# Hybrid decoder layer: norm products, chunk states and transposed tiles in another order

**Profiler page.** One profiled execution on the slowest core, in us unless ns is written; L12 is line 12 of the kernel. 1 busy time (PEld: TensorE's weight loads), 2 busy tenths in 40 slices (PEclk: granted clock), 3 DMA queues, 4 the chain that ended last, 5 costly groups with the idle time before them and its releaser, 6 DMA issues.

```text
span 1336.4 us, 20813 instructions; the slowest of 8 cores (1324.8 to 1336.4 us)
## 1 busy us (share of the span) xinstructions
PE 1188.9 (89%) x7528; PEld 614.6 (46%) x7528; DVE 687.6 (51%) x978; ACT 419.7 (31%) x543; POOL 367.9 (28%) x369
## 2 busy tenths in 40 slices
PE   5798989898789955799999997999999999999994
PEld 4553464635365533534444443444444444444442
DVE  6877839495777468732254534463422241143223
ACT  5571242423452235632224150422121121112111
POOL 4105636342454223121216161311110020020002
PEclk9899989898999955799999998999999999999997
DMA  9846969694938961697226229465264154226011
GB/s 164 174 133 151 124 133 130 96 140 92 126 49 121 122 231 48 200 228 244 101 97 228 85 95 315 157 208 202 79 217 148 45 196 167 95 79 236 1 26 69
DMA packets 45523, 185.59 MB, mean 139 GB/s; under 512 B 5520, under 2 KB 16528, under 8 KB 34960
## 3 DMA queue, kind: packets, MB, share of 16 engines
q0 software_dynamic: 14848, 66.62, 28.7%
q1 hardware_dynamic: 30576, 117.64, 26.7%
HBM read 193.73 MB, written 58.70 MB: 189 GB/s over the span
## 4 chain that ended last, share of the span: by engine, by line
PE 78%; DVE 8%; issue 5%; ACT 4%; DMA 3%; POOL 0%; DVEq 0%; ACTq 0%; POOLq 0%; SPq 0%
PE ps L1092 23%; PE ps L1111 12%; PE ps L804 9%; PE ps L1021 8%; PE ps L850 6%; PE ps L1061 4%; PE ps L818 3%; PE ps L905 2%; PE ps L1036 2%; PE ps L1031 2%; DMA xin<-x 2%; PE ps L836 2%; PE ps L1006 2%; DVE BM L414 1%; DMA XJ<-x 1%
## 5 line engine op out<-in xcount | busy, mean ns | idle before, releaser
L1092 PE MATMUL ps<-xT,WF 128*128 128x512 bf16 x1408 | 308.3, 382 | 0.2
L1092 PEld LDWEIGHTS ps<-xT,WF 128*128 128x128 bf16 x1408 | 138.3, 98 | 168.9 <-issue 5.7
L804 PE MATMUL ps<-xT,WB 128*128 128x512 bf16 x768 | 183.3, 386 | 8.5 <-DVE RC L345 5.3
L717 DVE TENSOR_TENSOR AT<-ps,SG 128x512 bf16<-128x512 f32 x88 | 60.8, 691 | 213.0 <-PE ps L1092 201.8
L1111 PE MATMUL ps<-Wdn,AT 128*128 128x512 bf16 x704 | 154.3, 382 | 4.5 <-DVE AT L717 3.4
L1414 POOL TENSOR_SCALAR_AFFINE_SELECT PB<-PB 128x512 bf16<-128x512 bf16 x150 | 106.8, 731 | 149.1 <-ACT PB L1151 149.1
L1474 POOL TENSOR_TENSOR PRE<-PRE,LN 128x1024 f32<-128x1024 f32 x16 | 37.5, 2344 | 362.1 <-DVE PRE L702 362.1
L1310 ACT ACTIVATE SG<-ps 128x512 f32<-128x512 f32 x88 | 52.5, 597 | 223.6 <-PE ps L1092 218.2
L1151 ACT ACTIVATE PB<-ps 128x1024 bf16<-128x1024 f32 (+1 forms) x96 | 80.0, 833 | 131.7 <-PE ps L818 130.7
L1021 PE MATMUL ps<-xT,WG 128*128 128x512 bf16 x512 | 115.7, 379 | 0.0
L804 PEld LDWEIGHTS ps<-xT,WB 128*128 128x128 bf16 x768 | 71.4, 99 | 90.7 <-issue 20.3
(11 more groups left out here) (165 smaller groups left out, 1459.0 us busy)
## 6 DMA issues: line engine op xcount, KB each, us to landing
WF<-ffb SPq DMA_DIRECT2D x44, 1024.0 KB, 6.5
WG<-gtb SPq DMA_DIRECT2D x24, 512.0 KB, 3.5
ffb<-w_ff POOLq DMA_DIRECT2D x11, 1024.0 KB, 40.2
XJ<-x POOLq DMA_DIRECT2D x16, 512.0 KB, 3.7
hscr<-HT POOLq DMA_DIRECT2D x16, 512.0 KB, 3.2
XJ<-hscr SPq DMA_DIRECT2D x16, 512.0 KB, 4.1
out<-PRE POOLq DMA_DIRECT2D x16, 512.0 KB, 3.4
WB<-w_qkv POOLq DMA_DIRECT2D x5, 1536.0 KB, 13.3
```

What stands on the lines that cost most here:

```text
L717: e.tensor_tensor(out=AT[:, f, :], in0=PS[1 + 2 * (f % 2)], in1=SG[:], op=ALU.mult).then_inc(v_at, 1)
L804: ins = e.matmul(PS[bank], lhsT=WB[it % 2][:, kt, off:off + 128], rhs=xT[:, kt, tc * 512:(tc + 1) * 512], start=(kt == 0), stop=(kt == NKT ...
L1092: ins = e.matmul(PS[2 * (f % 2) + which], lhsT=WF[kk % NWS][:, kt, which, (f % 2) * 128:(f % 2) * 128 + 128], rhs=xT[:, kt, qt * 512:(qt + ...
```

**Timings so far.**

- time, median of 3 runs: 1340.34 us (1338.84 to 1341.05)
- profiled execution: 1337.93 us, span of its slowest core 1336.4 us
- spans of the eight cores: 1324.8 to 1336.4 us
- TensorE busy: 1188.9 us (89%)
- VectorE busy: 687.6 us (51%)
- ScalarE busy: 419.7 us (31%)
- GpSimd busy: 367.9 us (28%)
- chain that ended last: PE 78%, DVE 8%, issue 5%, ACT 4%, DMA 3%

**Task.**

```python
q, k, v, u, gate_logits = split(x @ w_in)            # per token
q, k = rope(q), rope(k)
for g, (window, dilation) in enumerate(((128, 1), (512, 4), (2048, 16))):
    o_g, lse_g = dilated_causal_attention(q[g], k[g], v[g], window, dilation)
attn  = sum_g softmax_g(lse_g) * o_g                 # = sum of numerators / sum of denominators
y_ssm = GLU(gelu(Re(C h) + D u))                     # h: diagonal complex scan over time
mixed = sig(gate0) * (attn @ w_attn_br) + sig(gate1) * (y_ssm @ w_ssm_br)
h = layer_norm(alpha * x + mixed @ w_out)
x = layer_norm(alpha * h + (silu(h @ Wg) * (h @ Wu)) @ Wd)
```

**Patch.**

- `norm_mul` of VectorE goes from before `states_out` and `states_scan` of a step to behind them; in the last pass it is now in the step of its `norm_exp`, and the sixth product comes from the end of the scan into step 15. In the fourth pass the Ln and Exp of six of the eight products come one step later.
- `chunk_states` of TensorE goes in front of the scores of the next block.
- The four transposed tiles of a chunk go to banks 4 to 7 rather than to banks 4 and 5 in turn. The third and fourth wait for the residual additions that read banks 6 and 7, the chunk for the copies of the chunk before, and the output projection into banks 6 and 7 (`mix_proj`) for the copies out of them.

```diff
 # VectorE, a step of the attention
                 phases_step(e, it, bi)
-                for m in NORM_MUL.get((it, bi), ()):
-                    norm_mul(e, it // 5, m)
...
                 if h is not None:
                     states_scan(e, h)
+                for m in NORM_MUL.get((it, bi), ()):
+                    norm_mul(e, it // 5, m)
                 if bi:
                     accumulate(e, it, bi - 1)
...
-    NORM_LN = {(3, 0): (0,), (3, 1): (1,), (3, 2): (2,), (3, 4): (3,), (3, 6): (4,), (3, 8): (5,), (3, 10): (6,),
-               (3, 12): (7,), (5, 5): (0,), (5, 7): (1,), (5, 9): (2,), (5, 11): (3,), (5, 13): (4,), (5, 15): (5,)}
+    NORM_LN = {(3, 0): (0,), (3, 1): (1,), (3, 3): (2,), (3, 5): (3,), (3, 7): (4,), (3, 9): (5,), (3, 11): (6,),
+               (3, 13): (7,), (5, 5): (0,), (5, 7): (1,), (5, 9): (2,), (5, 11): (3,), (5, 13): (4,), (5, 15): (5,)}
     NORM_MUL = {(3, 1): (0, 1), (3, 3): (2,), (3, 5): (3,), (3, 7): (4,), (3, 9): (5,), (3, 11): (6,), (3, 13): (7,),
-                (5, 6): (0,), (5, 8): (1,), (5, 10): (2,), (5, 12): (3,), (5, 14): (4,)}
+                (5, 5): (0,), (5, 7): (1,), (5, 9): (2,), (5, 11): (3,), (5, 13): (4,), (5, 15): (5,)}
...
     def dve_scan_end(e):
         states_out(e, 7)
-        norm_mul(e, 1, 5)
...
     def h_out(e, c):
-                          in_=chunks(PS[4 + j % 2].bitcast(BF16), NKT)).then_inc(v_ht, 1)
+                          in_=chunks(PS[4 + j % 4].bitcast(BF16), NKT)).then_inc(v_ht, 1)
 # TensorE, a step of the attention
                 projection(e, it + 1, todo[:1])
+                h = scan_half(it, bi)
+                if h is not None:
+                    chunk_states(e, h)
                 if bi < 15:
                     scores(e, it, bi + 1)
...
-                h = scan_half(it, bi)
-                if h is not None:
-                    chunk_states(e, h)
                 if bi:
                     values(e, it, bi - 1)
...
     def mix_proj(e, c):
         e.wait_ge(g_mx, 8 * c + 8)
+        if c >= 2:
+            e.wait_ge(v_ht, 4 * (c - 1))
...
     def h_transpose(e, c):
+        e.wait_ge(a_gate, min(64, 16 * (c + 3)))
+        if c:
+            e.wait_ge(v_ht, 4 * c)
         for j in range(4 * c, 4 * c + 4):
-            if j % 4 < 2:
-                e.wait_ge(a_gate, min(64, 16 * (c + 3)))
-            else:
-                e.wait_ge(v_ht, j - 1)
+            if j % 4 == 2:
+                e.wait_ge(v_res, min(32, 8 * (c + 2)))
             e.wait_ge(a_hb, j + 1)
-            pst = PS[4 + j % 2].bitcast(BF16)
+            pst = PS[4 + j % 4].bitcast(BF16)
```

**Estimate beforehand.** VectorE was to become the limit in the scan stretch, TensorE to be it directly behind each transpose gap. Savings of 8, 8.4 and 1.5 us, together 18 us, gave 1322.5 us, range 1316 to 1331.

**After the run.** Change in run time: -1.3%.

| | before | after |
|---|---|---|
| time, median of 4 runs | 1340.28 us | 1323.01 us (1318.08 to 1327.57) |
| ratio after to before | | 0.9873, 95% interval 0.9852 to 0.9895 |
| profiled execution | 1337.93 us | 1327.57 us |
| span of its slowest core | 1336.4 us (core 3) | 1326.0 us (core 5) |
| TensorE busy | 1188.9 us | 1181.6 us |

The kernel is 17.3 us faster.

A forecast was written before the change was run, and what follows sets the result against it.

The forecast's parts named there:

- Chunk states: Attention's scan stretch: chunk states moved in front end VectorE's waits for them, making VectorE the limit; about 9 us, 8 counted.
- The rival: Scan stretch: chunk states hold back scores, stretch grows some 22 us against 10 us saved elsewhere; 1352 us, slower at 0.03.
- Four banks: Transposes of four chunks: third tile waits only for the last residual addition; 2.7, 2.6, 2.7 and 0.4 us, sum 8.4 us.
- Norm order in the fourth pass: Fourth attention pass: logarithm one step later removes most of ScalarE's 20.9 us wait, early TensorE waits unchanged; 1.5 us saved.

**Why the prediction was right, and where its terms were not.**

The time was forecast at 1322.5 us and came out at 1323.01 us, inside the range of 1316 to 1331 us. Tried alone, one of the three terms was 4.8 us larger than forecast, one 1.9 us larger, and one 3.9 us smaller and of the other sign. That the sum came within 0.5 us is luck; that the kernel became faster by about this much is not.

**The main cause is two of the three parts: four banks for the transposed tiles, and the chunk states ahead of the scores.** The kernel before with the four banks alone took 1327.47 us (13.2 us less than the 1340.66 us beside it), with the chunk states in front alone 1330.77 us (9.9 us less). The third part, the other order of Ln and norm products, alone made it 2.4 us slower (1343.03 us). 13.2 + 9.9 - 2.4 = 20.7 us against the 17.3 us of all three together.

**Chunk states: forecast 8 us, right in mechanism and near in size.** The step was that VectorE would stop waiting for chunk states that stood behind a swap, an exponential and scores, and become the limit. Its waits for them went from seven (13.6 us) to the first one alone, and the stretch from first to last chunk state from 70.3 to 62.7 us with this part alone. The other parts gave nothing here: with the other order of norm products alone the stretch stayed at 70.3 us. The rival, that scores held back by chunk states would lengthen the stretch, did not happen: TensorE waits 21.1 us for exponentials there even after the change, while VectorE is busy 9.4 of every 10 us.

**Four banks: forecast 8.4 us, measured 13.2 us; the mechanism was right, the term too small.** The step was that the third tile would no longer wait until VectorE has copied the first one out of its bank; in the first chunk that wait went from 2.76 to 0.15 us. The sum took the idle times at the third transposed tile and nothing else. That is the step that was mis-sized: it put the clock at nothing. On the slowest core the granted clock stood at 0.70 to 0.80 in the windows of 3 and 4 us behind the gaps, which means that part of each ran at the lower of TensorE's two levels: (1 - 0.71) x 3 + (1 - 0.72) x 3 = 1.7 us behind the first chunk's gap. With four banks the same windows show 1.00.

That it is the clock was tried directly: with the gaps filled by unread matmuls and every wait for the copies ending as late as before, the kernel still became faster (ratio 0.9976, 0.9958 to 0.9995), and the first down projection went from 39.6 to 38.0 us, as with the four banks. The traces give the size: from the third chunk's mixing to the end of the first down projection the lower level lasted 18.8 us in the kernel before (median of eight cores), 8.5 us with four banks and 8.5 us with the gaps filled. 10.3 us less at half the clock are, as an estimate, 5.1 us; with the 8.4 us forecast for the idle time that is 13.5 us, against 13.2 measured. With the gaps filled, where only the clock could gain, it was 3.2 us by the ratio (0.7 to 5.7).

The Trainium skill, "TensorE: Matmul & The Clock Gate", section "HAM oscillation — how this bites in real kernels", tells of matmuls that start slow again after a wait, there one of 3 to 5 us. The windows here agree, 11 matmuls in 3 us against 15 or 16, behind waits that were mostly shorter (0.8 to 3.4 us on the slowest core). TensorE's busy time falling from 1188.9 to 1181.6 us with the same matmuls fits it too. The second chunk gave less than its 3.41 us of idle time: a wait of 4.39 us for a residual addition, whose rows of x landed late, took the copy's place.

**Norm order in the fourth pass: forecast 1.5 us saved, measured a loss; here the step failed.** The prediction said that the logarithm one step later removes most of ScalarE's 20.9 us of waiting for norm products, and counted that as a gain. It does remove most (4.2 us are left), but it was not asked who needs the result, and when. The product stays in its step, so it now waits for a Ln and an Exp of the same step: VectorE waits 13.2 us for them in three places, up to 7.1 us, with the accumulations queued behind it. Before, VectorE waited 1.9 us for them. The pass took 78.4 us for 73.8. It happens in steps 11 and 13, where VectorE has no rotations left that would bring it there later: with the Ln and Exp of those two products alone put back by a step, the pass takes 73.9 us. With the whole old order in the fourth pass and the rest of the change, it takes 74.1 us; that kernel ran in 1321.65 us, not clear of the 1323.01 us. So the cause of the longer pass is shown; how much of its 4.5 us reaches the time of the kernel is not.

**Open.** The parts do not add up to the whole by 3.4 us. The intervals of the four ratios reach 1.8 to 3.5 us to either side, so this is not clear of noise. Of what the stretches show, 0.9 us goes this way (the scan stretch is 62.7 us with the old order of products and 63.6 us with the new one) and 1.4 us the other way (the fourth pass lost 6.0 us with the new order alone and 4.6 us in the full change). The time is that of the slowest of eight cores, and its runs spread by up to 9.5 us, so the rest was not traced.

**What to carry to other kernels.**

Price a gap of TensorE by its idle time and by the granted clock of the microseconds behind it; a gap of under 3 us cost 1.7 us more than its length here, on the cores where the clock fell behind it. When a wait of one engine is removed by moving its work later, look at the consumer of that work at once: the same step that cut ScalarE's waits from 20.9 to 4.2 us raised VectorE's from 1.9 to 13.2 us. On engines that run in order, put first what the limiting engine waits for, and give tiles that are drained late banks of their own.

**What the runs showed of the hardware.**

In the kernel before, the granted clock fell behind gaps of TensorE as short as those at the fourth chunk's transposed tiles: 0.82 us and then 1.16 us before the down projection, with 0.77 and 0.80 in the windows of 4 us that follow. It does not fall each time. In this one execution the gaps are 0.82 us and 1.15 to 1.37 us on all eight cores, but the clock fell on cores 2, 3, 4 and 7 alone; the first down projection took 39.6 us on these four and 38.0 us on the others. Between the matmuls before and behind, there are besides the gaps 32 transposes of 128 columns each; whether these take part in the drop, or the idle time alone brings it, no run here separates. With unread matmuls in the gaps it fell there on no core.

Two kernels ran on another chip, the one with the gaps filled and the changed kernel with two Ln and Exp of the fourth pass put back. There the kernel before took 1348.14 us, for 1340.66 us on the first chip. No trace of the kernel before was taken there, so what makes up this difference is not shown. In the two kernels, both traced there, a third value of the granted clock shows, between the two levels, in stretches where TensorE is busy without a gap; windows of the kernel with the gaps filled, core 0:

```profile
848.00:851.00 3.00, 3.00 (x13) 1.27 (x12) 2.42 (x2) 0.61 (x2) 2.44 (x2) 0.81 0.70 216
905.00:908.00 3.00, 3.00 (x13) 1.26 (x12) 2.24 (x2) 1.31 (x2) 2.33 (x3) 0.81 0.76 179
```

That is 13 matmuls in 3 us. On this core it lasted twice 15 us before the first down projection, which is (1 - 0.81) x 30 = 5.7 us by estimate, enough for the longer feed-forward stretches of that kernel. It came and went on pairs of cores together: 0 and 1, 4 and 5, 6 and 7; cores 2 and 3 never showed it. The Trainium skill, "TensorE: Matmul & The Clock Gate", section "Seeing it yourself", tells of a current limit that takes a whole die to 13/16 of the clock (0.81) once three of its cores run dense matmuls. The value agrees. The rest does not: here it took pairs of cores for some microseconds at a time, and in the changed kernel, from 880 to 883 us, the same feed-forward work runs at 1.00 with 15 matmuls in 3 us. The value stands in the traces of both kernels profiled on that chip and in none of the other six.
